# One step of a hybrid attention and mLSTM layer on eight cores: near tokens first, normed ahead of the modulation, and a first up-projection block on tokens not yet divided by their norm

**Profiler page.** One profiled execution on the slowest core, in us unless ns is written; L12 is line 12 of the kernel. 1 busy time (PEld: TensorE's weight loads), 2 busy tenths in 40 slices (PEclk: granted clock), 3 DMA queues, 4 the chain that ended last, 5 costly groups with the idle time before them and its releaser, 6 DMA issues. The chain is left out here.

```text
span 490.4 us, 7401 instructions; the slowest of 8 cores (485.0 to 490.4 us)
## 1 busy us (share of the span) xinstructions
PE 456.5 (93%) x2741; PEld 382.8 (78%) x2741; DVE 359.2 (73%) x638; ACT 230.1 (47%) x387; POOL 66.2 (14%) x74
## 2 busy tenths in 40 slices
PE   0878999999999999999989989978799999999997
PEld 0314588887888998888868846758799999999997
DVE  1439798685898975667249985653887999999862
ACT  2536271434004764251032335545477768687740
POOL 0006142000000101121063102320000011110000
PEclk9987999999999999999999997999989999999999
DMA  8988838704465893336079234426947677678601
GB/s 227 323 272 264 254 126 245 251 0 173 128 216 171 266 332 132 94 116 221 0 179 188 100 122 132 145 53 210 313 168 290 231 288 268 249 267 267 239 1 51
DMA packets 26355, 92.85 MB, mean 189 GB/s; under 512 B 3012, under 2 KB 3908, under 8 KB 25808
## 3 DMA queue, kind: packets, MB, share of 16 engines
q1 hardware_dynamic: 25440, 90.41, 56.6%
q10 hardware_dynamic: 720, 1.45, 1.0%
q0 software_dynamic: 160, 0.52, 0.3%
HBM read 90.41 MB, written 1.96 MB: 188 GB/s over the span
## 5 line engine op out<-in xcount | busy, mean ns | idle before, releaser
L860 DVE SCALAR_TENSOR_TENSOR pj_mod_acc<-raw_slices,keep_csilu,pj_mod_acc 128x512 f32<-128x512 f32 x70 | 53.1, 759 | 12.7 <-DMA raw_slices<-in_stream 5.9
L313 PE MATMUL fi_acc<-fi_h,late_high_slices 128*128 128x296 f32 x192 | 51.4, 351 | 2.4 <-DVE fi_h L1858 2.4
L310 PE MATMUL fi_acc<-fi_h,late_low_slices 128*128 128x148 f32 x192 | 44.1, 237 | 0.0
L275 DVE TENSOR_TENSOR low_slices<-raw_slices,high_slices 128x512 fp32r<-128x512 f32 x53 | 35.1, 708 | 7.7 <-ACT high_slices L269 7.5
L313 PEld LDWEIGHTS fi_acc<-fi_h,late_high_slices 128*128 128x128 f32 x192 | 37.2, 194 | 2.7 <-DVE fi_h L1858 2.7
L269 ACT ACTIVATE high_slices<-raw_slices 128x512 fp32r<-128x512 f32 x58 | 34.6, 628 | 8.0 <-PE pj_unit L313 3.3
L310 PEld LDWEIGHTS fi_acc<-fi_h,late_low_slices 128*128 128x128 f32 x192 | 37.2, 196 | 0.0
L304 DVE TENSOR_TENSOR late_low_slices<-raw_slices,late_high_slices 128x1024 fp32r<-128x1024 f32 x25 | 30.1, 1220 | 7.9 <-ACT late_high_slices L297 7.5
L313 PE MATMUL fi_acc<-fi_g,late_high_slices 128*128 128x296 f32 x120 | 30.3, 341 | 0.0
L297 ACT ACTIVATE late_high_slices<-raw_slices 128x1024 fp32r<-128x1024 f32 x25 | 26.0, 1050 | 4.9 <-PE fi_acc L313 4.9
L310 PE MATMUL fi_acc<-fi_g,late_low_slices 128*128 128x148 f32 x120 | 27.6, 232 | 0.0
(11 more groups left out here) (311 smaller groups left out, 1256.1 us busy)
## 6 DMA issues: line engine op xcount, KB each, us to landing
raw_slices<-in_stream SPq DMA_DIRECT2D x116, 512.0 KB, 6.2
more_raw_slices<-in_stream SPq DMA_DIRECT2D x35, 512.0 KB, 6.6
tokens<-in_xT SPq DMA_DIRECT2D x4, 1024.0 KB, 12.8
mx_bias<-in_bias SPq DMA_DIRECT2D x8, 384.0 KB, 3.5
fi_x<-in_x_own SPq DMA_DIRECT2D x1, 592.0 KB, 5.7
mx_state<-in_start SPq DMA_DIRECT2D x1, 516.0 KB, 4.3
out_new_state<-mx_state SPq DMA_DIRECT2D x1, 516.0 KB
out_new_v<-values SPq DMA_DIRECT2D x1, 512.0 KB
```

The source lines that it names most:

```text
L275: return eng.tensor_tensor(lo, self.raw_at(PLACE["w", i]), hi.bitcast(F32), ALU.subtract)
L310: low = lambda: pe.matmul(out[:, 0:n], a[1], b[:, 0, :], start=False, stop=False)
L313: mm = pe.matmul(out, a[0], b, start=first, stop=last)
L860: dve.scalar_tensor_tensor(out=to, in0=raw, scalar=csilu[:, k:k + 1], in1=to, op0=ALU.mult, op1=ALU.add).then_inc(w.mod_used, 1)
```

**Starting point.**

- median of 3 runs: 494.83 us (494.73 to 496.05)
- the profiled execution: its own time, its span (slowest core): 492.23 us, 490.4 us
- busy: TensorE, VectorE, ScalarE, GpSimd: 93%, 73%, 47%, 14% of the span
- DMA: 92.85 MB, mean 189 GB/s

**Reference program.**

```python
def layer(x, cvec, attend, latent, st_f, st_b, ...):
    sh1, sc1, g1, sh2, sc2, g2 = jnp.split((silu(cvec) @ w_mod + b_mod)[:, None, :], 6, axis=-1)
    h = rmsnorm(x, norm1_g) * (1 + sc1) + sh1
    out, ... = mixer(h, w_in, ...)      # neighbourhood attention and two-way mLSTM, one projection in, one out
    x = x + g1 * out
    h = rmsnorm(x, norm2_g) * (1 + sc2) + sh2
    u = h @ w_up                        # 1024 -> 5632
    u = up[:, :-2] * conv_w[0] + up[:, 1:-1] * conv_w[1] + up[:, 2:] * conv_w[2] + conv_b   # up: u padded by a token
    gate, val = jnp.split(u, 2, axis=-1)
    return x + g2 * ((silu(gate) * val) @ w_down)
```

**Change tried.**

- The 640 near tokens are read ahead, the far ones behind the value projection's weights. The near ones are squared, summed and divided by their norm (`norm`) while the modulation slices come in; gain and shift are applied afterwards (`high_near`, `low_near`). The far tokens get squares, sums (`far_sums`) and norm of their own later on.
- On TensorE four near tiles instead of three are multiplied slice by slice in the first half of the value projection; gates and value tile of the far tokens follow behind those of the near ones.
- All low parts of the far tokens move from GpSimd to VectorE; modulation blocks 4 to 11 are read and multiplied later.
- In `finish`, up-block 0 is multiplied on `h0 = x * gain` without division by the norm, with the modulation's shift as two further columns (150 for 148). The squared sums are taken after its third slice. Then the block's result is multiplied by the reciprocal norm and the shift's column is added, at no edge token outside the sequence.
- The raw ring is unchanged; the ring of split slices in `project` has 10 for 9, and some row buffers lie in other memory.

```diff
-S, S_MIX, S_END = 9, 10, 14
+S, S_MIX, S_END = 10, 10, 14
...
     weights(GATE_N + IN_N // 2)
     mod(2, 3)
     weights(IN_N // 2)
+    weights(IN_N)
     mod(4)
     mod(5)
-    weights(IN_N)
     mod(6)
+    weights(4 * IN_N)
     mod(7)
     mod(8)
-    weights(4 * IN_N)
+    weights(IN_N)
     mod(9)
-    weights(IN_N)
     mod(10)
     mod(11)
     weights(2 * KT + UP_BLOCKS * KT + 2 * DOWN_N)
...
-        xT = space[:, 0:KT * TOK].rearrange("p (k n) -> p k n", k=KT)
+        x_far = space[:, 0:KT * FAR].rearrange("p (k n) -> p k n", k=KT)
+        x_near = space[:, KT * FAR:KT * TOK].rearrange("p (k n) -> p k n", k=KT)
...
         def _(sp):
+            sp.dma_start(cols[:, :], io["cols"]).then_inc(cols_in, 16)
             for j in range(4):
-                sp.dma_start(xT[:, 2 * j:2 * j + 2, :], io["xT"][:, 2 * j:2 * j + 2, :]).then_inc(x_in[j], 16)
+                sp.dma_start(x_near[:, 2 * j:2 * j + 2, :], io["xT"][:, 2 * j:2 * j + 2, 0:NEAR]).then_inc(near_in[j], 16)
+            w.load(sp, PLACE["w", GATE_N + KT])
+            for j in range(4):
+                sp.dma_start(x_far[:, 2 * j:2 * j + 2, :], io["xT"][:, 2 * j:2 * j + 2, NEAR:]).then_inc(far_in[j], 16)
             w.load(sp, PLACE["m", MOD_BLOCKS - 1, KT - 1] + 1)
         @block.gpsimd
...
-            def low_far(k):
-                pool.wait_ge(far_shifted, k + 1)
-                pool.tensor_tensor(h_far[:, k, 1, :], xT[:, k, NEAR:], h_far[:, k, 0, :].bitcast(F32), ALU.subtract).then_inc(h_lo_far, 1)
-            w.pool(pool, range(6))
-            for k in range(KT):
-                low_far(k)
-                w.pool(pool, {5: [7], 7: [9]}.get(k, []))
+            pool.wait_ge(h_lo_near, 1)
+            w.pool(pool, range(GATE_N + KT))
...
             for j in range(KT // 2):
                 pe.wait_ge(added, j + 1)
-                for c in range(2):
-                    at = slice(c * BLK, (c + 1) * BLK)
+                for at in (slice(0, BLK), slice(BLK, NEAR)):
                     mm = pe.matmul(two[:, at], ones[:, :], sq_sum[j % 2][:, at], start=(j == 0), stop=(j == KT // 2 - 1))
                 mm.then_inc(summed, 1)
             mod_slices(1, range(KT))
...
+            def gates_near(k):
+                if k % 4 == 0:
+                    w.wait_low(pe, k // 4)
+                pe.wait_ge(h_lo_near, k + 1)
+                gate_product(rows[:, 0:BLK], slice(0, BLK), k, h_near, k == 0, k == KT - 1)
+                gate_product(rows[:, BLK:NEAR], slice(BLK, NEAR), k, h_near, k == 0, False)
+            def gates_far(k):
+                pe.wait_ge(h_lo_far, k + 1)
+                mm = gate_product(rows[:, NEAR:TOK], slice(0, FAR), k, h_far, False, k == KT - 1)
+                if k % 4 == 3:
+                    mm.then_inc(w.released, 1)
+            def far_sums():
+                pe.wait_ge(mod_read, 4)
+                for j in range(2):
+                    pe.wait_ge(far_added, 3 * j + 3)
+                    mm = pe.matmul(spare[:, 0:FAR], ones[:, :], sq_sum[j][:, NEAR:], start=(j == 0), stop=(j == 1))
+                mm.then_inc(far_summed, 1)
...
             first, rest = range(KT // 2), range(KT // 2, KT)
             pe.wait_ge(mod_read, 2)
-            mod_slices(3, range(3))
+            row_at = {(0, 3): [0], (1, 1): [1], (1, 3): [2, 3], (2, 1): [4], (2, 3): [5], (3, 1): [6], (3, 3): [7]}
             for k in first:
-                gates([k])
-                for t in range(3):
+                gates_near(k)
+                for t in range(4):
                     token_tile(MV, t, kv_bank(t), False, [k])
-                if k == 0:
-                    mod_slices(3, range(3, 5))
-                if k == 1:
-                    mod_slices(3, range(5, KT))
-                    mod_columns(2, 3)
-            for t in range(3, KV_BANKS):
-                token_tile(MV, t, kv_bank(t), False, first)
-            gates(rest)
-            for t in range(KV_BANKS):
+                    mod_slices(3, row_at.get((k, t), []))
+            token_tile(MV, 4, kv_bank(4), False, [0, 1])
+            mod_columns(2, 3)
+            token_tile(MV, 4, kv_bank(4), False, [2, 3])
+            for k in rest:
+                gates_near(k)
+                mm = token_tile(MV, 0, kv_bank(0), False, [k])
+                if k < KT - 1:
+                    token_tile(MV, 1, kv_bank(1), False, [k])
+            mm.then_inc(kv_done, 1)
+            token_tile(MV, 1, kv_bank(1), False, [KT - 1]).then_inc(kv_done, 1)
+            far_sums()
+            for t in range(2, NT):
                 token_tile(MV, t, kv_bank(t), False, rest).then_inc(kv_done, 1)
-            kv_block(MV, KV_BANKS)
+            pe.wait_ge(kv_read, 1)
+            for k in range(KT):
+                gates_far(k)
+                mm = token_tile(MV, NT, kv_bank(NT), False, [k])
+            mm.then_inc(kv_done, 1)
+            kv_block(MV, NT + 1)
...
             def beside_keys(t):
-                for blocks, at in (((4,), 1), ((5,), 2), ((6,), 4), ((7,), 5), ((8,), TT - 1)):
+                for blocks, at in (((4,), 3), ((5,), 5), ((6,), TT - 1)):
...
                 if t == 3:
-                    mod_columns(9)
+                    mod_columns(7)
...
+                if t == 0:
+                    mod_columns(8)
                 if t == 2:
+                    mod_columns(9)
+                if t == 3:
                     mod_columns(10)
             mod_columns(11)
...
-            act.dma_start(cols[:, :], io["cols"]).then_inc(cols_in, 16)
             act.wait_ge(cols_in, 16)
             act.activation(csilu[:, :], cols[:, COLS["c"]], ACT.Silu).then_inc(silu_c, 1)
+            act.preload_act_table_set(LOG_AND_EXP)
             for k in range(KT):
-                act.wait_ge(x_in[k // 2], 16)
+                act.wait_ge(near_in[k // 2], 16)
                 if k >= 2:
                     act.wait_ge(added, k // 2)
-                act.activation(sq[k % 2], xT[:, k, :], ACT.Square).then_inc(squared, 1)
...
+            act.wait_ge(summed, KT // 2)
+            near = rstd[:, 0:NEAR]
+            link.wait(act.activation(near, two[:, 0:NEAR], ACT.Ln, scale=1.0 / D, bias=keep["eps"][:, 0:1]))
+            act.activation(near, near, ACT.Exp, scale=-0.5).then_inc(rstd_done, 1)
+            mod_row_out(1)
+            w.act(act, range(2))
...
+            def high_near(k):
+                act.wait_ge(normed, k + 1)
+                act.wait_ge(gained, k // 4 + 1)
+                act.activation(h_near[:, k, 0, :], x_near[:, k, :], ACT.Identity, bias=shift_of(k), scale=gain[:, k:k + 1]).then_inc(h_hi, 1)
+            def high_far(k):
+                act.wait_ge(scaled, k + 1)
+                act.activation(h_far[:, k, 0, :], x_far[:, k, :], ACT.Identity, bias=shift_of(k)).then_inc(far_hi, 1)
+            for k in range(KT // 2):
+                high_near(k)
+                if k < 2:
+                    w.act(act, range(2 + 2 * k, 4 + 2 * k))
+            mod_row_out(3)
+            w.act(act, range(6, 7))
+            for k in range(KT // 2, KT):
+                high_near(k)
+                if k < KT - 1:
+                    w.act(act, [k + 3])
+            for k in range(KT):
+                act.wait_ge(far_in[k // 2], 16)
+                if k >= 2:
+                    act.wait_ge(far_added, (0, 1, 3, 4)[k // 2])
+                act.activation(sq[k % 2][:, NEAR:], x_far[:, k, :], ACT.Square).then_inc(far_squared, 1)
             take_v(0)
+            act.wait_ge(far_summed, 1)
+            link.wait(act.activation(rstd[:, NEAR:], spare[:, 0:FAR], ACT.Ln, scale=1.0 / D, bias=keep["eps"][:, 0:1]))
+            act.activation(rstd[:, NEAR:], rstd[:, NEAR:], ACT.Exp, scale=-0.5).then_inc(far_rstd, 1)
+            act.wait_ge(h_lo_near, KT)
+            for to, name in ((li, "mask_i"), (lf, "mask_f"), (mats[:, :], "mats"), (cos[:, :, :, :], "cos"), (sin[:, :, :, :], "sin"), (keep["pick"][:, :, :], "pick")):
+                act.dma_start(to, io[name]).then_inc(small_in, 16)
             take_v(1)
+            for k in range(KT):
+                high_far(k)
+                if k in (2, 4, 6):
+                    take_v(k // 2 + 1)
...
-            def scale(k):
-                dve.scalar_tensor_tensor(out=xT[:, k, :], in0=xT[:, k, :], scalar=gain[:, k:k + 1], in1=rstd, op0=ALU.mult, op1=ALU.mult)\
+            def norm(k):
+                dve.tensor_tensor(x_near[:, k, :], x_near[:, k, :], rstd[:, 0:NEAR], ALU.mult).then_inc(normed, 1)
+            def shift_of(k):
+                return modc[:, mod_at(SH1, k):mod_at(SH1, k) + 1]
+            def low_near(k):
+                dve.wait_ge(normed, k + 1)
+                dve.tensor_scalar(h_now[k % 2], x_near[:, k, :], gain[:, k:k + 1], shift_of(k), ALU.mult, ALU.add).then_inc(shifted, 1)
+                dve.wait_ge(shifted, k + 1)
+                dve.wait_ge(h_hi, k + 1)
```

(183 more changed lines are left out.)

120 lines of the change are left out of this document (54 added, 66 removed).

**Forecast.** TensorE was taken as the bound, busy throughout after its first projection product up to 338 us. From 494.8 us: minus 9 (start), plus 3.5 (give-back), plus 2.5 (up-blocks), less 0.5 (clock), hence about 491.3 us, range 487.0 to 495.5.

**Outcome.** The kernel now needs 6.5% more time.

The changed kernel took 527.87 us (527.58 to 528.03), the kernel before beside it 495.44 us (494.73 to 497.29): a ratio of 1.0646, 95% interval 1.0618 to 1.0673, some 32 us slower. The profiled execution took 527.83 us, its span on the slowest core is 526.0 us.

What follows compares the result with a forecast made beforehand.

Steps and rivals of the forecast that it cites:

- the start: Up to the first projection product: earlier sums, ring release and modulation, norm off the path; about 9 us gained.
- After that TensorE is busy throughout up to 338 us: From the value projection's give-back to 338 us: no further TensorE waits, so some 5.5 us of gain pass through.
- The give-back in the value projection: After the first product: part of the start's gain returned through near-tile waits and far sums; 3.5 us in the sum.
- the second gain: First half of the value projection, all near tiles there: second gain, shift and high half become a wait of about 2 us.
- the far sums: Formerly ahead of the dense work, the far tokens' sums now stand on TensorE for about 1.3 us.
- their wait: At the far sums: TensorE waits about 1.5 us for squares and adds.
- The last stage: Second norm and first up-blocks: idle time filled, but squared sums exposed and VectorE late; 2.5 us lost net.
- the exposed squared sums: Middle of the new first up-block: the squared sums stay there and cost about 2 us.
- VectorE's extra 6 us: Up-blocks: low parts (3.3), norm product (0.8) and shift additions (1.5) added to a nearly full VectorE; blocks 1 and 2 wait.
- The clock dip: Second norm, 353 to 362.5 us: TensorE's clock fell to 0.82, worth 1.7 us; the new first up-block fills this.
- The strongest way to the other side: Start yields only 3 us, TensorE stops in the second half, VectorE's backlog costs 5 us: 497 us; slower given 0.17.
- the far chain: In the 497 us case: the far tokens' chain, like the second-half gain, stops TensorE for several us.

**Why the prediction was wrong.**

The prediction was 491.3 us (487.0 to 495.5), 3.5 us faster; the kernel took 527.87 us, 32 us slower.

**What held: the start.** The prediction said that sums over 640 instead of 1024 tokens free the weight ring earlier and that the norm leaves the path, 9 us at the first projection product. It stands 5.5 us earlier in the mean of the cores, 6.8 us on the slowest ones (39.1 for 45.9 us). The mechanism is right and the size was too large. The sums ended 4.0 us earlier (20.9 for 24.9 us) where 7 were forecast, and the modulation row was copied 3.8 us earlier (32.19 for 35.94 us) where 6 were forecast; the way from there to the first product became 3.1 us shorter, about as forecast. Also, the start of before itself spreads over 42.8 to 45.9 us among the cores, and the prediction took the latest.

**The step that failed: "After that TensorE is busy throughout up to 338 us, so what is left, some 5.5 us, should pass through."** The prediction read TensorE's full row as a property of the stage and did not follow the changed order of VectorE, ScalarE and the weight stream behind the value projection. Before, TensorE waited at most 0.4 us for the low parts of a block's weights. The change moved three things against each other, and TensorE stood still for 8.53 us and 13.29 us, with the products after each wait at half clock for a while (granted clock 0.59 in 125.7 to 131.7 us, 0.50 in 244.4 to 250.0 us). This is the main cause that was shown; with both waits mended and the last stage put back, 17 of the 32 us came back:

- *Keys of the mLSTM, 8.53 us.* The gate rows are some 19 us of small operations one after another on VectorE and ScalarE, and the splitting of the keys' weights stood behind them in both programs. The kernel before had the gates of all 1024 tokens early (rows from 89.1 us). With the far tokens last the rows began at 105.4 us and ended at 124.7 us, and TensorE had been through with the values at 117.2 us. With the splitting ahead of the rows the wait was gone (the keys' first product at 116.2 us for 125.7 us), the attention values started 8.9 us earlier on a core that had begun 0.9 us earlier, and the mean span of the cores fell by 6.1 us (521.4 to 515.3 us). With the far tokens' gate products made early, on near tokens' values, the rows and the keys both began 5.9 us earlier; the wait only fell to 7.8 us.
- *Values of attention, 13.29 us.* Two orders, both new. A block of eight modulation slices was read ahead of these weights and held places of the 12-slice ring until VectorE came to it; ScalarE waited 7.22 and 2.21 us for the transfers of the weights behind it. With that block read and multiplied behind them the wait was 4.39 us. And the low parts stood behind the last key tile's sum, which cannot come before TensorE's last product of that tile; with them ahead of it the wait was gone, and the kernel took 520.3 instead of 527.9 us (ratio 1.050 for 1.065, mean span 512.3 for 521.4 us).

The Trainium skill, page "PSUM — Partial Sum Buffer", section "Engine vs sequencer instructions", says that the queues of ScalarE, VectorE and GpSimd are strict first in, first out. By that rule an operation that waits holds up all behind it, and the traces agree: VectorE made the keys' low parts from 124.9 us on while they stood behind the gate rows, and from 111.9 us on when they stood ahead of them.

**The give-back in the value projection was mis-sized.** The prediction named 2 us for the second gain, 1.3 us for the far sums and 1.5 us for their wait, and put only 3.5 us of these 4.8 into the sum. The stage from the first product to its end grew from 65.4 to 78.1 us. Read from the traces: idle TensorE 3.8 us for 1.0; a granted clock of 0.94 for 0.98, which is 4.7 us for 1.3; the far sums 1.0 to 1.8 us; more of the modulation rows inside the stage, 8.0 us for 5.7. These make some 10 of the 12.7 us; the rest was not taken apart. It is not a matter of the orders behind it: with all three orders mended and the old last stage this stage still took 77.4 us.

Part of this is work and slow clock that the change moved from ahead of the first product to behind it, and the prediction did not count it. Before, TensorE multiplied three slices of modulation block 3 while the first tokens were being scaled (5.28 us at a granted clock of 0.50, up to 46.0 us), and its clock was full from the first projection product on. Now all of that block stands in the value stage, and the first 6 us of projection products run at 0.50, which costs 3 us. So the start that was bought at 6.8 us was worth less than it looked.

Another part is the wait for the far tokens' squares, 2.31 us, with slow clock behind it (0.59 in 85.6 to 89.8 us, 1.7 us lost). In the run with the far tokens' gate products made early this wait was 0.81 us, the clock stayed at 1.00 behind it, and the stage took 74.6 us. No run undid the new order of the value stage alone, so the rest of the split is read from the traces and not shown.

With all three orders mended and the old last stage the kernel took 508.85 us beside 492.2 us. Of the mean span that stayed, some 14 us, the start and the value stage together are 5.5 us. The stretch from the keys' first product to attention is 7.9 us: two waits of 1.78 and 1.85 us ahead of column products of modulation blocks, which the kernel before has not, and about 5 us of slow clock behind them.

**The last stage: right mechanism, too small.** The prediction counted 2.5 us lost, by the exposed squared sums and by VectorE's extra 6 us. The changed last stage alone cost 4.3 us (ratio 1.0087, interval 1.0051 to 1.0123). TensorE's waits there were 5.4 us in place of 2.4 us: 2.2 us until VectorE had the last four tiles of x1 (the tokens after the output projection), which the inserted low parts now delay, and 3.2 us for low parts of weights in up-blocks 1 and 2, as VectorE began the convolution with its backlog. The clock dip that the prediction wanted filled stayed (granted clock 0.81 in 381 to 390 us of the changed kernel, for 0.82 before): the sums still wait in the middle of the block.

**The strongest way to the other side** was named as 497 us, by a start that yields little, stops of several us at the second gain and the far chain, and a backlog of VectorE in the up-blocks. The losses in the value stage and the last stage are of this kind, but the two long waits in between, 21.8 us, are in neither case.

**The sum.** By the traces: -6.8 start, +12.7 values, +8.1 and +13.3 waits, +4.4 attention values (half clock behind the wait, a third modulation block), +4.9 last stage, -1.1 for the others: 35.6 us of span but for rounding. By the runs: 17 us come back with the three orders and the old last stage, 15 us stay. The times of single mends (ratios 1.056, 1.059, 1.060 for 1.065) overlap in their intervals; only the two orders ahead of the attention values together (1.050) and all together (1.031) stand clear. In the mean span of the cores, which varies by about 1 us between executions of the changed kernel (521.4 us), each stands clear: 516.0 us with modulation block 8 behind, 518.8 us with the far gates early, 515.3 us with the keys' splitting ahead.

**What to carry to other kernels.**

A full TensorE row is no store of slack: when the start of a stage moves, follow every in-order engine and the weight ring through the next two block changes, and ask of each split of weights what stands ahead of it and when that can be ready. A long serial chain that depends on the last tile belongs behind the splitting of the next block's weights, and slices that are multiplied late must not be read ahead of slices that TensorE wants soon. Reckon a wait at more than its length, since the products behind it can run at half clock at first: 13.29 us of waiting cost 2.8 us more here, and in the run with all orders mended a wait of 1.78 us cost 3.4 us more. And when a stage's first product comes earlier, look at what stood ahead of it and stands behind it now.

**What was not expected of the hardware.**

- After the wait of 13.29 us TensorE's granted clock was 0.50, the lower of its levels (1.2 and 2.4 GHz), for 244.4 to 250.0 us, that is 2.8 us lost. The first projection products, which follow a stretch with few products (TensorE busy 0.55 of the last 3.1 us), are also at half clock: 0.50 in 39 to 45 us, 3 us lost. Before, modulation products kept TensorE busy from 40.7 to 46.0 us at 0.50, and the projection ran at full clock from 46 us on. So part of the gain of an earlier start was lost in it. The Trainium skill, page "TensorE: Matmul & The Clock Gate", section "Part 1: The HAM clock gate (the "warmup" mystery)", has the clock depend on how busy the array was; these rows agree.
- The same part of the program, unchanged, puts its first projection product at 42.8 to 45.9 us on the eight cores of one execution, and at 41.9 us on the slowest core of another kernel with the same start. Differences of 3 us at this place, where transfers are awaited (DMA share 0.98 in 35 to 40 us), are within this spread.
